# A decoder layer in one kernel: three raw weight buffers for the projector, its first tiles split during the input projection, another ScalarE order in mixer B, and a last stage rebuilt on TensorE and VectorE

**Profile.** One profiled execution on the slowest core, in us unless ns is written; L12 is line 12 of the kernel. 1 busy time (PEld: TensorE's weight loads), 2 busy tenths in 40 slices (PEclk: granted clock), 3 DMA queues, 4 the chain that ended last, 5 costly groups with the idle time before them and its releaser, 6 DMA issues. The chain is left out here.

```text
span 2782.0 us, 35412 instructions
## 1 busy us (share of the span) xinstructions
PE 2311.3 (83%) x13331; PEld 2013.5 (72%) x13331; DVE 1810.8 (65%) x1721; ACT 1358.0 (49%) x1283; POOL 337.9 (12%) x224
## 2 busy tenths in 40 slices
PE   6989888678679786578844999999999999999962
PEld 6989778668667675578733787777777778777750
DVE  2217455458663343536445888889889888888848
ACT  2115454263252352123213676777777777777731
POOL 0000102016000000000222011101111111111104
PEclk8889998889877897789956999999999999999985
DMA  3213225661416434174125899999999999999953
GB/s 110 68 45 101 69 73 157 205 186 51 137 45 201 133 111 145 65 235 127 69 108 197 328 372 360 373 368 369 370 375 369 380 360 368 369 369 367 368 217 128
DMA packets 292410, 615.25 MB, mean 221 GB/s; under 512 B 25924, under 2 KB 186096, under 8 KB 258716
## 3 DMA queue, kind: packets, MB, share of 16 engines
q1 hardware_dynamic: 258988, 554.68, 55.4%
q0 software_dynamic: 12112, 34.30, 3.2%
q10 hardware_dynamic: 21216, 24.95, 2.6%
HBM read 549.86 MB, written 66.64 MB: 222 GB/s over the span
## 5 line engine op out<-in xcount | busy, mean ns | idle before, releaser
L2535 DVE TENSOR_TENSOR ew_lo<-ew_raw,ew_hi 128x2048 fp32r<-128x2048 f32 x384 | 874.8, 2288 | 146.0 <-ACT ew_hi L2584 144.9
L2584 ACT CAST ew_hi<-ew_raw 128x2048 fp32r<-128x2048 f32 x384 | 732.9, 1916 | 292.2 <-PE bank L2487 224.5
L363 PE MATMUL bank<-x_hi,p_hi 128*128 128x256 f32 (+1 forms) x1184 | 369.0, 312 | 85.2 <-DVE p_lo L341 61.8
L363 PE MATMUL bank<-x_lo,p_hi 128*128 128x256 f32 (+1 forms) x1184 | 355.8, 300 | 0.0
L363 PE MATMUL bank<-x_hi,p_lo 128*128 128x256 f32 (+1 forms) x1184 | 354.2, 299 | 0.0
L363 PEld LDWEIGHTS bank<-x_hi,p_hi 128*128 128x128 f32 x1184 | 246.9, 209 | 107.4 <-issue 74.6
L2487 PE MATMUL bank<-ew_hi,ex_hi 128*128 128x512 f32 x1024 | 279.5, 395 | 0.4 <-DVE ex_lo L2540 0.4
L2487 PE MATMUL bank<-ew_hi,ex_lo 128*128 128x512 f32 x1024 | 275.5, 391 | 0.0
L2487 PE MATMUL bank<-ew_lo,ex_hi 128*128 128x512 f32 x1024 | 275.0, 391 | 0.0
L363 PEld LDWEIGHTS bank<-x_lo,p_hi 128*128 128x128 f32 x1184 | 246.7, 208 | 1.6 <-issue 1.6
L363 PEld LDWEIGHTS bank<-x_hi,p_lo 128*128 128x128 f32 x1184 | 245.1, 207 | 0.0
(11 more groups left out here) (485 smaller groups left out, 3913.2 us busy)
## 6 DMA issues: line engine op xcount, KB each, us to landing
ew_raw<-in_moe_w SPq DMA_DIRECT2D x384, 1024.0 KB, 7.0
p_raw<-in_w_in SPq DMA_DIRECT2D x74, 512.0 KB
columns<-p_out ACTq DMA_DIRECT2D x74, 260.0 KB, 2.1
pa_w_raw<-in_w_in SPq DMA_DIRECT2D x10, 1024.0 KB
combine_arena<-choice_out SPq DMA_DIRECT2D x4, 2048.0 KB, 13.5
mg_gate<-columns SPq DMA_DIRECT2D x24, 260.0 KB, 4.4
cs_kv<-in_cache_kv_w SPq DMA_DIRECT2D x3, 2048.0 KB, 14.0
rows<-p_rows ACTq DMA_DIRECT2D x20, 256.0 KB, 2.4
```

The costliest lines, as they stand in the source:

```text
L363: last = pe.matmul(out[:, 0:b - a], w[:, i % 3, k, :], x[:, k, a:b], start=(k == 0 and j == 0), stop=(k == KT - 1 and j == 2))
L2535: dve.tensor_tensor(m.w_lo[:, p % RING, :], m.raw[:, p % RAW, :], m.w_hi[:, p % RING, :].bitcast(F32), ALU.subtract).then_inc(s_lo, 1)
L2584: act.copy(m.w_hi[:, p % RING, :], m.raw[:, p % RAW, :]).then_inc(s_hi, 1)
```

**Starting point.**

| | before |
|---|---|
| median of three runs | 2788.06 us (2787.62 to 2790.49) |
| the profiled execution | 2783.66 us, its span 2782.0 us |
| PE busy | 2311.3 us, 83% |
| DVE busy | 1810.8 us, 65% |
| ACT busy | 1358.0 us, 49% |
| POOL busy | 337.9 us, 12% |
| mean granted TensorE clock | 0.895 |
| cast of a projector tile, L337 ACT | 74 of them, mean 1051 ns |
| subtraction of a projector tile, L341 DVE | 74 of them, mean 1323 ns |
| PE 0:190, 190:1180, 2712:2782 us, busy | 167.38, 754.05, 14.98 us |

**Task.**

```python
h = x @ w_in                                  # columns z, xBC, dt, then B's q, f, i, g, C's q, k, v, merge gates
ya, conv, ssm = mixer_a(h)                    # conv of 4, SSD scan with state
yb, hgrn = mixer_b(h)                         # gated linear recurrence
yc, kv = mixer_c(h)                           # dilated window attention, three groups
y = sum(sigmoid(gate_i) * (y_i @ w_branch_i))
x1 = layernorm(ALPHA * x + y @ w_out, ln1_g, ln1_b)
p = router(x1)                                # 4 experts and 4 gates of each token
m = sum_k gates[:, k] * (act(x1 @ w1[e_k] + b1[e_k]) @ w2[e_k] + b2[e_k])
out = layernorm(ALPHA * x1 + m, ln2_g, ln2_b)
```

**Change tried.** The projector gets a third raw buffer, and its loads wait for the subtraction of one tile earlier. The first three tiles are loaded, cast and subtracted at the end of the input projection, and TensorE computes the first one ahead of mixer A's first wait. Some of ScalarE's projector steps in A move. In mixer B, ScalarE takes the root and logarithm of f before the Silu of q. In mixer C's stage for sampled tokens some loads of raw tiles are issued between those of the caches. `combine` begins with the tile of 8 rows, has five row buffers, loads each tile of x1 by itself, adds two of the four gated rows by matmuls with diagonal matrices of gates (`pick`), and does gain and shift on VectorE, those of a tile within the norm of the next. Some small buffers move into others.

```diff
--- before.py
+++ after.py
@@ -108,7 +108,7 @@
-        self.p_raw = self.sb(ctx, "p_raw", [128, 2, KT, 128])
+        self.p_raw = self.sb(ctx, "p_raw", [128, 3, KT, 128])
         self.p_hi, self.p_lo = (self.sb(ctx, n, [128, 3, KT, 128], R32) for n in ("p_hi", "p_lo"))
@@ -155,7 +155,7 @@
-        self.arena = self.sb(ctx, "combine_arena", [128, 6 * SLOT])
+        self.arena = self.sb(ctx, "combine_arena", [128, 8 * SLOT])
@@ -216,7 +216,7 @@
-def project(nc, m, t, name, first, last, units):
+def project(nc, m, t, name, first, last, units, pj):
@@ -245,6 +245,8 @@
                     .then_inc(s_w[c % 2], 16)
+            for i in range(3):
+                pj.load(sp, i)
@@ -290,6 +292,8 @@
             evacuate(dve, dve.tensor_copy, 0, s_ev, split)
+            for i in range(3):
+                pj.low(dve, i)
@@ -298,6 +302,8 @@
             evacuate(act, act.copy, 1, s_ea, split)
+            for i in range(3):
+                pj.high(act, i)
@@ -306,7 +312,7 @@
         st = Stage(nc, ctx, "pj")
-        self.s_w, self.s_rows = ([st.sem(f"{n}{i}") for i in range(2)] for n in ("w", "rows"))
+        self.s_w, self.s_rows = ([st.sem(f"{n}{i}") for i in range(k)] for n, k in (("w", 3), ("rows", 2)))
         self.s_out = [st.sem(f"out{i}") for i in range(3)]
@@ -329,22 +335,22 @@
         c0 = self.first + 128 * i
-        sp.dma_start(self.m.p_raw[:, i % 2], self.t["w_in"][0, :, c0:c0 + 128].rearrange("(k p) n -> p k n", p=128))\
-            .then_inc(self.s_w[i % 2], 16)
+        sp.dma_start(self.m.p_raw[:, i % 3], self.t["w_in"][0, :, c0:c0 + 128].rearrange("(k p) n -> p k n", p=128))\
+            .then_inc(self.s_w[i % 3], 16)
     def high(self, act, i):
-        act.wait_ge(self.s_w[i % 2], 16 * (i // 2 + 1))
-        act.copy(self.m.p_hi[:, i % 3], self.m.p_raw[:, i % 2]).then_inc(self.s_hi, 1)
+        act.wait_ge(self.s_w[i % 3], 16 * (i // 3 + 1))
+        act.copy(self.m.p_hi[:, i % 3], self.m.p_raw[:, i % 3]).then_inc(self.s_hi, 1)
...
         dve.wait_ge(self.s_hi, i + 1)
-        dve.tensor_tensor(self.m.p_lo[:, i % 3], self.m.p_raw[:, i % 2], self.m.p_hi[:, i % 3].bitcast(F32), ALU.subtract)\
+        dve.tensor_tensor(self.m.p_lo[:, i % 3], self.m.p_raw[:, i % 3], self.m.p_hi[:, i % 3].bitcast(F32), ALU.subtract)\
             .then_inc(self.s_lo, 1)
...
             if kind == "half" and h == 1 and i + 3 < self.count:
-                sp.wait_ge(self.s_lo, i + 2)
+                sp.wait_ge(self.s_lo, i + 1)
                 self.load(sp, i + 3)
@@ -454,7 +460,7 @@
         units.append(("chan", DT0, AH, TP, T, [(dts_raw, AH, 0, TS)]))
-        project(nc, m, t, "pa", Z0, BQ0, units)
+        project(nc, m, t, "pa", Z0, BQ0, units, pj)
         mixer_a_steps(nc, m, t, o, pj, y_d, ctx, R0, zr, raw, raws, zs, dtr, dts_raw, z)
...
@@ -549,8 +554,6 @@
             sp.dma_start(rows[28:29, :], t["conv_b"]).then_inc(s_ld, 16)
-            pj.load(sp, 0)
-            pj.load(sp, 1)
             sp.dma_start(dtb, t["dt_bias"][0].partition_broadcast(128)).then_inc(s_ld, 16)
@@ -558,8 +561,6 @@
             sp.dma_start(o["conv_s"][0, :, 0:2, :], t["state_conv"][0, :, 1:3, :]).then_inc(s_out, 16)
-            sp.wait_ge(pj.s_lo, 1)
-            pj.load(sp, 2)
             sp.wait_ge(s_cs, 1)
@@ -568,6 +569,7 @@
         def _(pe):
+            pj.on_tensor(pe, 2)
             pe.wait_ge(s_ld, 16 * 8)
@@ -578,7 +580,7 @@
             last.then_inc(s_tp, 1)
-            pj.on_tensor(pe, 10)
+            pj.on_tensor(pe, 8)
@@ -673,8 +675,6 @@
             link = linker(dve, s_v)
-            pj.low(dve, 0)
-            pj.low(dve, 1)
             dve.wait_ge(s_ld, 16 * 8)
@@ -699,8 +699,6 @@
                 ins.then_inc(s_conv, 1)
-                if i == 2:
-                    pj.low(dve, 2)
                 if i in (3, 5, 7, 9, 11):
@@ -783,16 +781,12 @@
             link = linker(act, s_a)
-            pj.high(act, 0)
-            pj.high(act, 1)
+            pj.on_scalar(act, 1)
             act.wait_ge(s_pad, 2)
...
                     .then_inc(s_tap, 1)
-                if i == 4:
-                    pj.high(act, 2)
-                if i in (5, 9):
+                if i in (2, 5, 8):
                     pj.on_scalar(act, 1)
@@ -802,7 +796,7 @@
                 act.activation(xc[:, i, :], xc[:, i, :], ACT.Silu).then_inc(s_silu, 1)
-                if i in (1, 3, 4, 6, 7, 9, 10, 11):
+                if i in (1, 3, 5, 7, 9, 11):
                     pj.on_scalar(act, 1)
...
@@ -1336,13 +1330,13 @@
                 pj.on_scalar(act, 1)
-            act.wait_ge(s_q, 16)
-            act.activation(q, q, ACT.Silu).then_inc(s_qe, 1)
-            pj.on_scalar(act, 2)
             act.wait_ge(s_F, 1)
...
             act.activation(f, f, ACT.Ln).then_inc(s_ln, 1)
+            pj.on_scalar(act, 2)
+            act.wait_ge(s_q, 16)
+            act.activation(q, q, ACT.Silu).then_inc(s_qe, 1)
             pj.on_scalar(act, 2)
...
@@ -1815,9 +1809,11 @@
                 sp.dma_start(kv[g], src).then_inc(s_cache[g], 16)
+                if g < 2:
+                    pj.on_sync(sp, 2)
                 sp.dma_start(bias[:, 4 * g:4 * g + 4, :], rel[4 * g:4 * g + 4, g, 127:256].partition_broadcast(TS)).then_inc(s_b, 16)
             sp.dma_start(y_d[2][:, 0:2], ycT[:]).then_inc(s_yd, 16)
-            pj.on_sync(sp, 10)
+            pj.on_sync(sp, 6)
             pj.stored(sp, pj.count)
...
@@ -2167,13 +2163,13 @@
-    def __init__(self, st, bn, gain, shift, x):
-        self.bn, self.gain, self.shift, self.x = bn, gain, shift, x
+    def __init__(self, st, bn, gain, shift, x, tiles):
+        self.bn, self.gain, self.shift, self.x, self.tiles = bn, gain, shift, x, tiles
         self.s_stat, self.s_var, self.s_rstd, self.s_scale, self.s_xn, self.s_g, self.s_n = (
...
     def tile(self, c):
-        R = TILES[c][1]
+        R = self.tiles[c][1]
         return self.x[0:R, c, :], self.bn[0:R, 16 * (c % 4):16 * (c % 4) + 16], R
@@ -2625,81 +2621,92 @@
+    turn = [NC] + list(range(NC))
+    tiles = [TILES[n] for n in turn]
     with ExitStack() as ctx:
         st = Stage(nc, ctx, "f")
-        rows = [m.slot(i).rearrange("p (k d) -> p k d", k=TOPK) for i in range(2)]
-        x1 = m.arena[:, 2 * SLOT:2 * SLOT + NT * D].rearrange("p (c d) -> p c d", c=NT)
-        lng, lnb = m.slot(4)[:, 0:D], m.slot(4)[:, D:2 * D]
-        bn = m.slot(4)[:, 2 * D:2 * D + 64]
-        b2 = m.slot(5)[0:NE, 0:D]
-        s_ld, s_mm, s_v, s_out, s_r = (st.sem(n) for n in ("ld", "mm", "v", "out", "r"))
-        norm = LayerNorm(st, bn, lng, lnb, x1)
+        rows = [m.slot(i).rearrange("p (k d) -> p k d", k=TOPK) for i in range(4)] + [m.slot(4).rearrange("p (k d) -> p k d", k=TOPK)]
+        x1 = m.arena[:, 5 * SLOT:5 * SLOT + NT * D].rearrange("p (c d) -> p c d", c=NT)
+        rest = m.arena[:, 5 * SLOT + NT * D:8 * SLOT]
+        lng, lnb, bn, b2 = rest[:, 0:D], rest[:, D:2 * D], rest[:, 2 * D:2 * D + 64], rest[0:NE, 2 * D + 64:3 * D + 64]
+        pick = rest[:, 3 * D + 64:3 * D + 64 + NT * 2 * 128].rearrange("p (c k q) -> p c k q", c=NT, k=2)
+        s_b2, s_gain, s_mm, s_v, s_out, s_r, s_pk = (st.sem(n) for n in ("b2", "gain", "mm", "v", "out", "r", "pk"))
+        norm = LayerNorm(st, bn, lng, lnb, x1, tiles)
         s_n = norm.s_n
-        s_rows = [st.sem(f"rows{i}") for i in range(2)]
+        s_x1, s_rows = ([st.sem(f"{n}{i}") for i in range(NT)] for n in ("x1_", "rows"))
+        own = range(2)
         block = ctx.enter_context(nc.Block())
-        def load_rows(sp, c):
-            a, R = TILES[c]
-            sp.dma_start(rows[c % 2][0:R], ybuf[TOPK * a:TOPK * (a + R)].rearrange("(q k) d -> q k d", k=TOPK)).then_inc(s_rows[c % 2], 16)
...
         def _(sp):
-            sp.dma_start(x1[:, 0:NC, :], x1d[0:TP].rearrange("(c p) d -> p c d", p=128)).then_inc(s_ld, 16)
-            sp.dma_start(x1[0:TS, NC, :], x1d[TP:T]).then_inc(s_ld, 16)
-            sp.dma_start(b2, t["moe_b2"][0]).then_inc(s_ld, 16)
-            sp.dma_start(lng, t["ln2_g"][0].partition_broadcast(128)).then_inc(s_ld, 16)
-            sp.dma_start(lnb, t["ln2_b"][0].partition_broadcast(128)).then_inc(s_ld, 16)
-            for c in range(2):
-                load_rows(sp, c)
-            for c, (a, R) in enumerate(TILES):
-                if c + 2 < NT:
-                    sp.wait_ge(s_r, c + 1)
-                    load_rows(sp, c + 2)
+            sp.dma_start(b2, t["moe_b2"][0]).then_inc(s_b2, 16)
+            for c, (a, R) in enumerate(tiles):
+                sp.dma_start(x1[0:R, c, :], x1d[a:a + R]).then_inc(s_x1[c], 16)
+                sp.dma_start(rows[c][0:R], ybuf[TOPK * a:TOPK * (a + R)].rearrange("(q k) d -> q k d", k=TOPK)).then_inc(s_rows[c], 16)
+                if c == 0:
+                    sp.dma_start(lng, t["ln2_g"][0].partition_broadcast(128)).then_inc(s_gain, 16)
+                    sp.dma_start(lnb, t["ln2_b"][0].partition_broadcast(128)).then_inc(s_gain, 16)
+            for c, (a, R) in enumerate(tiles):
```

(61 more changed lines are left out.)

**After the run.** New time over old: 0.9761, so faster.

| | before | after |
|---|---|---|
| median of three runs | 2788.06 us | 2719.57 us (2718.71 to 2731.93) |
| ratio, 95% interval | | 0.9761 [0.9739, 0.9784] |
| span of the profiled execution | 2782.0 us | 2717.1 us |
| PE busy | 2311.3 us | 2327.7 us |
| DVE busy | 1810.8 us | 1794.0 us |

A forecast was written before the change was run, and what follows sets the result against it. It took the mixers as bound by three engines sharing one in-order schedule and the last stage by a VectorE chain. Gains of 25 us in each gave 2788 - 25 - 25 = 2738 us, range 2712 to 2762.

The forecast's parts named there:

- What bounds the mixers: Mixers, 190 to 1180 us: only TensorE's 51.8 us of waits for low halves is lost work; half, 26 us, is won.
- B's order, 4 us: Mixer B: 4 us won because B's forget gates no longer queue behind q.
- The splits behind the input projection, 5 us lost: After the input projection: splits of the first three tiles trail it, one cast and three subtractions, costing 5 us.
- The last stage, 25 us: Last stage, a VectorE chain: falls from 82 us to 57 us, a gain of 25 us.
- The step on TensorE: Last stage: four matmuls took 3.79 us, so six make some 5.7 us a tile and stay hidden.
- 8 + 8.5 = 16.5: Last stage's start: 8 us to the first sum, then a first tile of 8.5 us on VectorE.
- The sum of VectorE's steps by rows: Last stage, VectorE per tile: sum, statistics, gain and shift and small steps make 8.5 us, against 12.76 before.

**Why the prediction was right, and which of its steps were not.**

The forecast was 2738 us, range 2712 to 2762; measured were 2719.57 us against 2788.06. The direction and the range held, the gain was 68.5 us and not 50. The mixers gave 14.7 us more than forecast, the last stage 3.8 less, the stages in between 4.0 that the forecast didn't have, and 3.6 lie between the medians and the profiled executions.

The main cause of the measured outcome is the third raw buffer with the load that it lets start one tile earlier: ScalarE no longer stands still inside its program until a raw weight tile lands (156.2 us in 38 waits before, 43.6 in 8 after). With the load alone put back one tile (and, with it, the order of loads in mixer C's stage for sampled tokens, which took 100 us either way), the merge behind the mixers began at 1195.0 us in place of 1159.1, against 1198.8 before: 35.9 of the 39.7 us that the mixers gave, in a mark that is good to some 8 us. The last stage gave 21.2 us (84.0 to 62.8), and with the old one behind the new mixers it took 84.2 us again.

*What bounds the mixers.* The prediction held that only TensorE's waits for the low halves were lost time, 51.8 us, and counted half of them, 26 us. This step failed. TensorE waited for low halves for 61.8 us before (0 to 1250 us), 61.9 after the change and 62.0 with the late load put back, while the start of the merge moved by 39.7 us and back by 35.9. The longest of these waits, 10.8 us in B, is the same in all three: VectorE has B's own steps ahead of the subtraction, and the moment of the load didn't move it. The time was lost one engine further on. ScalarE runs one program in order, and behind each cast stand activations of the mixer itself. In C's attention loop ten casts waited 18.6 us for their raw tiles, mostly 1.7 us a step; the logarithm of the step and the exponential of the next came that much later, VectorE waited 34.6 us for the one and TensorE 22.7 us for the other; after the change these are 15.0 and 3.7. The loop fell from 112.8 to 92.5 us, and took 111.9 with the late load. Nor is ScalarE's queue itself lost time: in mixer A it fell by 51 us (60.3 to 9.4), and B's first load came 2.8 us earlier, 3.2 to 7.2 in the other five kernels with the early load. So the prediction was right that late raw tiles cost time and took the price from the wrong row; that half of 51.8 us came as near as it did is luck, as that row gave nothing.

*B's order, 4 us.* Right as far as shown: from B's first load to its attention 65.1 us with the old order, 60.8 to 63.6 in five executions with the new one, so 1.5 to 4.3 us. At the merge no effect is clear of the spread.

*The splits behind the input projection, 5 us lost.* A's first tap product started at 215.4 to 218.9 us in the seven executions that have the splits there, 213.5 before: 1.9 to 5.4 us later, which fits. But no run took these splits back alone, so their price in the whole isn't shown.

*The last stage, 25 us.* It gave 21.2. The step on TensorE failed: an instruction row of 3.79 us was taken for four matmuls, but it is the two matmuls of gates @ b2, as a float32 matmul of 512 columns is two instructions in the trace. The six of a tile are therefore twelve instructions, 10.4 us at the clock granted there, 0.50, and not 5.7, and they stood on the chain until VectorE's first full tile. That tile began 22.4 us after the first load, and 15.4 with all products on VectorE; the prediction had 8 + 8.5 = 16.5. This is the whole excess of the stage, 62.8 us in place of 57; the loss against the forecast is 2 us smaller because the stage before took 84.0 us (from its first load at 2697.99), and the prediction counted 82 from 2699.71. The sum of VectorE's steps by rows was right, 8.5 us forecast and 8.24 measured.

*What in the last stage earned the 21 us.* The loads and the short tile first earned 8.3 us alone (75.9 us with just these). Adding gain and shift on VectorE gave 9.6 more (66.3), adding TensorE's products instead gave 11.8 (64.1), and both together 13.1 (62.8). They are rivals for the same gain, the stretching of VectorE's products by GpSimd, which the one removes and the other halves; once two products are gone, GpSimd costs only 1.3 to 2.0 us more than VectorE doing that work itself.

*The stages in between.* 4.0 us of the profiled spans come from merge to experts, which the change leaves alone; the experts took 1190 to 1206 us in the profiled runs, and this belongs to that spread.

**What to carry to other kernels.**

When one engine's program mixes filler work with steps of the main chain, price a wait of the filler by what stands behind it in that program, on every engine that waits for it. Neither the filler's own consumer nor the sum of the waits gives the price: here the consumer waited as long as before (61.8 and 61.9 us), 51 us less of waiting were worth 3 to 7 us in mixer A, and 18.6 us less were worth 20.3 in C's loop. A third buffer with the load one tile earlier can pay even where the halves made from it already rotate through three. Before moving work to an idle engine, count instructions and not calls, and look at the clock that it is granted in that very stretch.

**What the runs showed of the hardware that was not expected.**

GpSimd and VectorE exclude each other, and it goes by operands. Products with two operands in SBUF went from 1.30 to 3.25 us beside a GpSimd tensor_tensor; statistics with one (1.28 us for two) kept their time, and so did a sum with one operand in PSUM (1.22 us) that ran beside GpSimd for 0.5 us. GpSimd pays too: its operation took 2.34 us with VectorE idle and 3.2 to 3.3 beside the products. The starts show turns: the one that started first ran its time, and the other finished behind it. With gain and shift alone back on GpSimd, a product from 2696.59 us ran its 1.30, GpSimd's first operation, started at 2696.78, ended at 2700.07, the product started at 2697.91 ended 1.1 us behind that, at 2701.17, and GpSimd's second operation, started at 2700.15, ended 2.2 us behind the product. So each GpSimd operation stretched at most one product: two of four before, one of two when TensorE had taken the others. The Trainium skill says this in "SBUF — State Buffer", section "Who interferes with whom": a VectorE instruction with two SBUF inputs contends with a GpSimd instruction that reads SBUF, as an exclusive lock and not as shared bandwidth. The traces agree, with the numbers above.

TensorE's clock rose within the last stage. Busy time of each engine, granted clock (PEclk), share of the DMA engines and GB/s in stretches of 10 us after the change:

```profile
2657.00:2667.00 10.00, 10.00 (x13) 1.33 (x11) 0.00 (x0) 1.46 (x2) 0.00 (x0) 0.50 1.01 365
2667.00:2677.00 10.00, 10.00 (x14) 3.66 (x14) 6.03 (x10) 1.44 (x2) 0.00 (x0) 0.59 1.03 430
2677.00:2687.00 10.00, 10.00 (x23) 3.91 (x22) 9.72 (x13) 1.44 (x2) 0.00 (x0) 1.00 0.85 359
```

It was 0.50, the lower level of 1.2 GHz, behind 11.1 us in which TensorE stood idle ahead of the first matmul, and 1.00, 2.4 GHz, from about 2676 us on, when TensorE had worked without a gap since 2656.61. The eight instructions of four matmuls went from 7.03 to 3.70 us with it. In the kernel before, where TensorE worked 14.98 us of this stage's last 70 and then nothing more, it stayed at 0.50 to the end. So the products cost TensorE double just where they stood on the chain.

A float32 matmul of 512 columns is two instructions in the trace and took 0.93 us at clock 1.00 (3.70 / 4). The Trainium skill, "FP8 and Floating Point Precision", section "TensorE Precision Notes", gives true FP32 four passes through the array; an estimate from that page, four passes of 512 columns at one column a cycle of 2.4 GHz, is 0.85 us, and the trace agrees within a tenth. That a column takes about a cycle is read from the traces too: at clock 1.00 the projector's matmuls of 264 columns start 0.12 us apart.
